# Ordering the tokens of a grid tile by columns instead of rows in a hybrid attention, recurrence and expert backbone

**Profiler page.** How to read it: one execution, slowest core, us unless ns; L and a number is a source line. 1 busy time by engine, 2 the same in 40 slices (tenths; PEclk the granted TensorE clock), 3 DMA queues, 4 the chain that set the end, 5 groups by cost and what they waited for, 6 DMA issues and landing times. The chain is left out here.

```text
span 3111.7 us, 68424 instructions
## 1 busy us (share of the span) xinstructions
PE 2638.8 (85%) x27112; PEld 1745.0 (56%) x27113; DVE 1091.6 (35%) x2328; ACT 926.9 (30%) x2036; POOL 389.9 (13%) x574
## 2 busy tenths in 40 slices
PE   4679999999978959999999359999959599999980
PEld 0157777777754536666766234544425466666650
DVE  2403323333343342222222564556444322222226
ACT  0114434344440003333333223334310033333332
POOL 0000000000001102222222310000011022222223
PEclk7799999999999979999999669999979699999995
DMA  9921111111105357999999650010042589999986
GB/s 319 405 71 51 58 46 45 51 40 58 44 21 164 102 202 285 416 409 405 417 417 418 210 154 27 27 40 27 0 164 88 217 351 411 408 417 417 418 341 225
DMA packets 182232, 652.36 MB, mean 210 GB/s; under 512 B 44544, under 2 KB 83456, under 8 KB 126816
## 3 DMA queue, kind: packets, MB, share of 16 engines
q1 hardware_dynamic: 151104, 547.80, 45.4%
q10 hardware_dynamic: 15456, 55.78, 4.6%
q0 software_dynamic: 15552, 47.20, 4.2%
HBM read 575.65 MB, written 75.07 MB: 209 GB/s over the span
## 5 line engine op out<-in xcount | busy, mean ns | idle before, releaser
L1085 PE MATMUL PS<-wt,xT 128*32 128x256 f32 x13056 | 754.4, 382 | 57.8 <-issue 27.7
L1085 PEld LDWEIGHTS PS<-wt,xT 128*32 128x32 f32 x13056 | 505.5, 110 | 276.8 <-issue 80.7
L654 PE MATMUL PS<-hT,slab 128*128 128x256 f32 x1920 | 444.0, 385 | 19.6 <-DMA slab<-in_na_w_qkv 10.4
L1025 ACT ACTIVATE y<-PS 32x256 f32<-32x256 f32 x832 | 311.6, 374 | 303.8 <-PE PS L1100 292.0
L654 PEld LDWEIGHTS PS<-hT,slab 128*128 128x128 f32 x1920 | 358.8, 192 | 76.0 <-issue 15.4
L1100 PE MATMUL PS<-wt,hidT 128*32 128x256 f32 x6528 | 395.7, 379 | 3.5 <-ACT y L1025 3.5
L1238 DVE STREAM_TRANSPOSE xT<-xg 128x256 f32<-128x256 f32 x210 | 93.5, 445 | 709.5 <-PE PS L1085 689.4
L1100 PEld LDWEIGHTS PS<-wt,hidT 128*32 128x32 f32 x6528 | 256.3, 110 | 100.8 <-issue 5.5
L990 POOL DMA_INDIRECT xg<-h_d,ib x216 | 211.3, 978 | 175.1 <-POOL ib L987 174.0
L589 DVE TENSOR_REDUCE low<-PS 128x1 f32<-128x256 f32 x160 | 66.1, 422 | 447.4 <-PE PS L635 376.2
L1019 ACT ACTIVATE th<-PS 128x128 f32<-128x128 f32 x210 | 58.3, 277 | 530.5 <-PE PS L1085 525.3
(11 more groups left out here) (238 smaller groups left out, 2523.6 us busy)
## 6 DMA issues: line engine op xcount, KB each, us to landing
wt<-in_w SPq DMA_DIRECT2D x256, 1024.0 KB
wt<-in_w2s SPq DMA_DIRECT2D x128, 1024.0 KB, 24.0
aw<-in_ada_w SPq DMA_DIRECT2D x48, 1024.0 KB
ys_d<-y ACTq DMA_DIRECT2D x52, 512.0 KB, 7.8
ys_d<-zero SPq DMA_DIRECT2D x8, 2368.0 KB
slab<-in_na_w_qkv SPq DMA_DIRECT2D x24, 512.0 KB, 3.9
x_d<-x_p ACTq DMA_DIRECT2D x18, 512.0 KB, 3.4
h_d<-hb_p ACTq DMA_DIRECT2D x18, 512.0 KB, 2.7
```

Source lines behind the costliest of these rows:

```text
L654: mm = pe.matmul(W, slab[m][:, k, :], hT[:, k, c * PIECE:(c + 1) * PIECE], start=(k == 0), stop=(k == KD - 1))
L1025: ins = a.activation(buf[STRIP * j:STRIP * (j + 1), g * QD:(g + 1) * QD], PS[32 * g:32 * g + 32, DOWN, 0:QD], ACT.Copy)
L1085: mm = t.matmul(PS[32 * g:32 * g + 32, UP, 0:QD], xT[:, k * 32:k * 32 + 32], wt[b][:, q, c * 1024 + g * QD:c * 1024 + g * QD + QD], start= ...
```

**Old kernel.**

- time, median of 3: 3113.51 us (3110.24 to 3113.85)
- profiled execution, its own time and its span: 3113.51 us, 3111.7 us
- busy: PE, DVE, ACT, POOL: 2638.8, 1091.6, 926.9, 389.9 us
- DMA share, 0 to 35 us and 35 to 170 us (modulation): 0.95, 0.92
- busy in 170 to 230 us (first pair's Q, K, V): PE, DVE: 49.97, 0.00 us
- busy in 980 to 1080 us (projection of layer 0): PE, DVE: 100.00, 40.78 us
- evacuation into hT in the combine stage (L1394): 1023 ns each

**Reference program.**

```python
# layer 0, for a latent query at (r, col) of the grid; rows = 16, GRID_W = 64
col_start = clip(cols - 16 // 2, 0, 64 - 16);  rs = clip(r - 8 // 2, 0, 16 - 8)
s_win = q . k over the 8 x 16 window * scale + rpb[dri, dci]   # relative-position bias
s_ctx = q . k over the 256 context keys * scale
p = softmax(concat(s_win, s_ctx));  o = p_win . v_win + p_ctx . v_ctx
xl = xl + gt1 * (o @ w_o + b_o);  xl = xl + gt2 * hier_moe(modulate(rmsnorm(xl)))
# layer 1: RG-LRU recurrence over tokens in natural order, hier_moe, final rmsnorm
```

**Patch.** The token at place p of a tile was the one at row p // 8, column p % 8 of the tile; now it is the one at column p // 16, row p % 16. The view through which x is loaded and x2_d is stored lists columns before rows; the mask and the host's bias table are built for the new order; the evacuation of the combine stage reads the tile in the new order and writes it to the same natural order of hT. The mask's operations go over all three key tiles at once.

```diff
         def by_columns(rows_ap, n):
-            return rows_ap.rearrange("(r c) d -> r c d", c=GRID_W)[:, bass.ds(n * TILE_COLS, TILE_COLS)]
+            return rows_ap.rearrange("(r c) d -> c r d", c=GRID_W)[bass.ds(n * TILE_COLS, TILE_COLS)]
...
-                        row = rr[:, 0:1]
-                        once(v.tensor_scalar(row, cst[:, C_TOK:C_TOK + 1], 1.0 / GC_, 0.5 / GC_ - 0.5, ALU.mult, ALU.add))
-                        once(v.tensor_scalar(row, row, MAGIC, None, ALU.add))
-                        once(v.tensor_scalar(row, row, MAGIC, None, ALU.subtract))
-                        once(v.scalar_tensor_tensor(out=cl[:, :], in0=row, scalar=-float(GC_), in1=cst[:, C_TOK:C_TOK + 1],
-                                                    op0=ALU.mult, op1=ALU.add))
+                        once(v.tensor_scalar(cl[:, :], cst[:, C_TOK:C_TOK + 1], 1.0 / GR, 0.5 / GR - 0.5, ALU.mult, ALU.add))
+                        once(v.tensor_scalar(cl[:, :], cl[:, :], MAGIC, None, ALU.add))
+                        once(v.tensor_scalar(cl[:, :], cl[:, :], MAGIC, None, ALU.subtract))
                         once(v.tensor_scalar(rr[:, 1:2], cl[:, :], WIN_W - 1.0, None, ALU.add))
                         penalty(colp[:, :], 3 * GC_, cl[:, :])
+                        once(v.scalar_tensor_tensor(out=rr[:, 0:1], in0=cl[:, :], scalar=-float(GR), in1=cst[:, C_TOK:C_TOK + 1],
+                                                    op0=ALU.mult, op1=ALU.add))
...
-                        tile = lambda w, n: mask[:, w, n * P:(n + 1) * P].rearrange("p (r c) -> p r c", c=GC_)
-                        for n in range(3):
-                            once(v.tensor_copy(tile(1, n), expand(rowp[:, :], (2, GC_))))
-                            once(v.tensor_tensor(tile(0, n), tile(1, n), expand(colp[:, n * GC_:(n + 1) * GC_], (1, GR)), ALU.max))
+                        grid = lambda w: mask[:, w, :].rearrange("p (c r) -> p c r", r=GR)
+                        once(v.tensor_copy(grid(1), expand(rowp[:, :], (1, 3 * GC_))))
+                        once(v.tensor_tensor(grid(0), grid(1), expand(colp[:, :], (2, GR)), ALU.max))
...
-                                    src = src.rearrange("p k (r c) -> p k r c", c=TILE_COLS)
-                                    to = hT[:, :, 0:L].rearrange("p k (r c) -> p k r c", c=GRID_W)[:, :, :, bass.ds(n * TILE_COLS, TILE_COLS)]
+                                    src = src.rearrange("p k (c r) -> p k c r", r=ROWS)
+                                    to = hT[:, :, 0:L].rearrange("p k (r c) -> p k c r", c=GRID_W)[:, :, bass.ds(n * TILE_COLS, TILE_COLS), :]
                                 else:
                                     to = hT[:, :, rows(n)]
...
 def tables(rpb):
-    row = k[None, :] % P // TILE_COLS - q[:, None] // TILE_COLS + WIN_H - 1
-    col = k[None, :] // P * TILE_COLS + k[None, :] % TILE_COLS - q[:, None] % TILE_COLS + WIN_W - 1 - TILE_COLS
+    row = k[None, :] % ROWS - q[:, None] % ROWS + WIN_H - 1
+    col = k[None, :] // ROWS - q[:, None] // ROWS + WIN_W - 1 - TILE_COLS
```

**Effect.** The kernel now needs 0.83% more time.

The kernel after takes 3140.49 us, the median of 4 runs (3133.24 to 3140.78), against 3113.68 us before: a ratio of 1.0083, 95% interval 1.0065 to 1.0100. That is 27 us slower. The profiled execution took 3139.11 us, with a span of 3137.4 us against 3111.7 us, so 25.7 us are to be found in the two traces.

A forecast was written before the change was run, and what follows sets the result against it. The prediction took transfers to set the pace in the modulation stage and counted only 8 tiles x 0.2 us = +1.6 us there, nothing elsewhere, giving 3115 us, with a range of 3107 to 3124 us.

The forecast's parts named there:

- The work of every engine keeps its size: Whole change: same matmuls, same 4 KB token rows moved, same tokens per expert; only the new addresses could cost time.
- The price of a tile in the modulation stage, 0.2 us: Modulation stage, loads of eight x tiles: finer break-up into single 4 KB rows adds 0.2 us a tile, 1.6 us altogether.
- That the transfers set the pace in the modulation stage: Modulation stage: transfers set the pace, TensorE waiting 66.8 us for ada_w pieces, with x tiles on the same 16 engines.
- Nothing in the projection: Projection, tile loads: they are fetched ahead of a busy TensorE, so no time was counted.
- Nothing in the combine stage: Combine stage: the store (5.2 us) and evacuation into hT stand beside a chain of VectorE operations; no time counted.
- Nothing for the mask: Mask building: two large operations replace six taking 1.56 us, but VectorE is idle for 60 us afterwards; nothing counted.
- The strongest way to the other side, 3122 us: Modulation stage: single rows add as much again as runs did, 8 x 1.0 us, giving 3122 us; slower had chance 0.21.

**Why the prediction was wrong.**

The prediction said no change, 3115 us with a range of 3107 to 3124 us. The kernel took 3140.49 us, 27 us more than before.

**The main cause.** Listing the columns of a tile ahead of its rows made the slowest dimension of each tile transfer 8 long instead of 16, and the transfers ran on 8 of the 16 DMA engines. No record names an engine; what shows it is the following: with the old token order, the old addresses and the old 32 KB runs, cutting each tile transfer into two of 8 grid rows each made the old kernel take 3138.64 us, 1.0079 of its own time (1.0062 to 1.0096), while cutting it across the width, with as many transfers but 16 long in the slowest dimension, left it at 3111.90 us, 1.0003 (0.9993 to 1.0012). And with the changed kernel still reading single 4 KB rows, but 16 of them as the slowest dimension (and 512 KB instead of 256 KB between the inner ones), the first Q, K, V matmul came at 167.9 us (169.6 before, 187.3 after the change), the projection's wait for the router's weights was 7.9 us (8.8 and 14.0) and the combine stage 85.5 us (85.4 and 89.5). The packet count of the profile page agrees without any run: 192 small packets fewer, 8 for each of 24 transfers, at the same bytes. So do the packet records: of the tiles' 4 KB packets that start from 20 to 60 us, more than 8 were under way at once for 10.7 of 22.2 us before and for 1.8 of 16.4 us after.

**"The work of every engine keeps its size."** This is the step that failed. It held for the bytes in sum and for the compute engines but for the mask and the evacuation, and it was never asked how the bytes are shared out among the 16 DMA engines. On 8 engines instead of 16, the load of each busy one doubles, from 8 rows of a tile to 16.

**The price of a tile in the modulation stage, 0.2 us.** This term of the sum was mis-sized: it measured 17.7 us / 8 = 2.2 us. It was read from a wrong comparison. In the projection of the kernel before a grid tile landed in 5.6 us and a contiguous context tile in 4.6 us, and the 1.0 us was put down to the break-up into runs; single 4 KB rows with 16 as the slowest dimension landed in 5.6 us as well, so a finer break-up costs nothing that can be seen. Nor did the packets become any finer: the page counts 43360 packets of 2 KB to under 8 KB before (126816 less 83456) and as many after (126624 less 83264). What the 1.0 us is, no run shows. Divided by the 8 rows more that each busy engine has to move, the 2.2 us are 0.28 us a row, which is near the mean duration of a 4 KB packet in the packet records (0.26 us from 20 to 70 us of the span before; 0.34 us from 0 to 20 us and 0.28 us from 40 to 70 us after). That agrees, but it is arithmetic and not a separate proof: in the first 70 us the DMA share fell from 0.99 to 0.93 and the rate from 308 to 272 GB/s, which is 6% and 12%, so some packets took longer too. In the first 20 us the mean 4 KB packet took 0.34 us after the change in place of 0.28 us, and the mean 8 KB packet, of ada_w, 0.60 us in place of 0.34 us; with 16 neighbouring rows as the slowest dimension they took 0.28 and 0.34 us again. Why a packet takes longer was not taken apart.

**That the transfers set the pace in the modulation stage.** This step held, and it is what turned the loss into time: TensorE's wait for ada_w grew by 17.2 us, nearly all of the 17.7 us of the stage. The pieces of ada_w are spread wider than the tiles now are: from 20 to 40 us more than 8 of their 8 KB packets were under way at once for 20.0 of 20.3 us after the change (16.8 of 20.5 us before). If they use all 16 engines, 8 of these are now late with tile rows; that is an inference, as no record names an engine.

**Nothing in the projection.** This failed. The later tiles are fetched ahead of a busy TensorE, as was said, but the router's weights are issued behind the first two tiles, and TensorE waits for those weights once, at the start. Before and after:

```profile
PE PS L863 <- DMA wr<-in_moe_w_expert: 8.8, 1, 8.8
```

```profile
PE PS L861 <- DMA wr<-in_moe_w_expert: 14.0, 1, 14.0
```

With single rows and 16 as the slowest dimension the wait was 7.9 us. The growth is 5.2 of the 7.1 us which projection and routing lost; the rest of it was not traced.

**Nothing in the combine stage.** This failed for the store and held for the evacuation. The steady step of a tile stayed at about 8 us, of which VectorE works 7.5 us, but at the start of the stage the stores of the first two tiles are issued close to the gather that fetches the experts' results for the third. VectorE's wait for that gather, in the timeline before and after (start, duration, instruction, idle time before it in brackets):

```profile
1764.95 0.75 DVE L1314 TENSOR_SCALAR y_c<-y_c,wb_c 128x1024 f32<-128x1024 f32 x1 [2.73 <-DMA y_c<-ys_d,ib_c]
```

```profile
1789.68 0.75 DVE L1312 TENSOR_SCALAR y_c<-y_c,wb_c 128x1024 f32<-128x1024 f32 x1 [5.57 <-DMA y_c<-ys_d,ib_c]
```

This wait grew by 2.8 us, the largest part of the stage's 4.1 us. It goes with the store: it was 2.56 us with the store's slowest dimension 16 long and the new evacuation, and 5.57 us with it 8 long and the old evacuation. The evacuation nearly doubled, from 1.02 to 1.93 us, and cost nothing that can be seen: in the first of these two runs the stage took 85.5 us, in the second 89.2 us (85.4 before, 89.5 after).

**Nothing for the mask.** This held as far as can be seen: the two large operations that build it take 0.92 us in place of 1.56 us for six, and attention as a whole went from 765.9 to 764.1 us. The 1.8 us are no more than the spread between traces: with the old mask and halves of the width the same stretch took 763.5 us.

**The strongest way to the other side, 3122 us.** It let the single rows cost as much again as the runs were thought to. It named the right place, the tile loads of the modulation stage, for the wrong reason, and its price, 1.0 us a tile, was less than half of the 2.2 us measured.

**What to carry to other kernels.**

When a change reorders the dimensions of a transfer, look at the length of the slowest one on both sides: with 16 a tile kept 16 small packets here, with 8 it had 8 and cost 2.2 us more in the modulation stage. The quickest sign in a profile is the count of small packets at equal bytes; a missing landing time is a weaker one, as a row whose transfers kept their shape lost it too. A transfer of 512 KB is small, but eight of them in a stage where transfers set the pace lengthened TensorE's wait for the pieces queued with them from 66.8 to 84.0 us.

**What the runs showed of the hardware.**

Loads of the same bytes in 4 KB packets on the same queue lengthened a transfer-bound stage by 2.2 us per 512 KB when their slowest dimension was 8 long and not 16 (187.3 us against 169.6 us with eight loads). Runs of 32 KB in DRAM were moved in 4 KB packets too, and rows 512 KB apart, read one by one, landed as fast as those runs (5.6 us a tile in the projection).

ScalarE's copy of 128x1024 float32 from PSUM into SBUF took 1.02 us when it wrote runs of 8 elements and 1.93 us when it wrote single elements 256 B apart. The Trainium skill, "SBUF — State Buffer", under "Door 1: The DMA port swizzle", says that SBUF is accessed by lines of 16 bytes and that each access to a new line pays a penalty; the two durations agree with that.
